# A hybrid decoder step: the samples' index scores two sequences to a product, their top-k on two halves of 128 rows, pages read ahead

## The edit

The samples' index scores take two sequences per product: queries of two stand block-diagonally in QIX, keys of four sequences in 128 rows of KIX, two tiles. The keys come by 32 gathers that GpSimd issues at the start of the recurrence (`index_keys_in`): KROW holds for each of 128 rows its page's row in memory. The sums go to 128 rows: the first 1024 keys of all 64 queries to rows 0 to 63, the rest with the new keys to rows 64 to 127. So SS is 128 rows of 1032, and the 32 rounds run on that; they keep what they find in LIST. `merge` then finds for each query the 256th largest of both halves' sorted lists, shares out ties, and writes the mask from the kept scores KEPT. The loop over groups in VectorE's prompt attention is written out, since rounds go to fixed places of LIST.

SyncE has no index keys to load any more. It loads sequence 0 at once, and `pages_of` reads sixteen page numbers into registers which then serve keys and values; for sequences 3 to 6 that is done ahead of a wait. Values 4 to 6 move from ScalarE to SyncE, keys 7 from SyncE to ScalarE, which reads its 16 numbers before the first exponentials. In the chunk loop the last level leaves out Mb. The core of the diff:

```diff
-                        nc.tensor.matmul(stream(3 * s + 1, s)[:, j, :], Yb[:, q, :], MTb[:, q, :], start=True, stop=True)
-                    for j, q in enumerate(range(4)[qs]):
-                        mm = nc.tensor.matmul(stream(3 * s + 2, s)[:, j, :], MTb[:, q, :], Yb[:, q, :], start=True, stop=True)
+                        mm = nc.tensor.matmul(stream(3 * s + 1, s)[:, j, :], Yb[:, q, :], MTb[:, q, :], start=True, stop=True)
+                    if l < levels - 1:
+                        for j, q in enumerate(range(4)[qs]):
+                            mm = nc.tensor.matmul(stream(3 * s + 2, s)[:, j, :], MTb[:, q, :], Yb[:, q, :], start=True, stop=True)
...
-            for h in range(8):
-                mm = nc.tensor.matmul(ps[0:32, 7, h * TS:(h + 1) * TS], C("ident")[:, 32 * (h % 4):32 * (h % 4) + 32],
-                                      QI[:, h // 4, TP:T], start=True, stop=True)
+            for i in range(2):
+                nc.tensor.matmul(ps[64 * i:64 * i + 64, 6, 0:TS], C("spread")[32:40, :], KW[32:40, TP:T], start=True, stop=True)
+            for i in range(4):
+                for h in range(8):
+                    mm = nc.tensor.matmul(ps[32 * i:32 * i + 32, 7, 16 * h:16 * h + 16], C("ident")[:, 32 * (h % 4):32 * (h % 4) + 32],
+                                          QI[:, h // 4, TP:T].rearrange("p (q b t) -> p b q t", q=2, b=4)[:, i], start=True, stop=True)
...
-                nc.vector.max(T8[0:TS, 0:8], SS).then_inc(S("top"), 1)
-                dve.wait_ge(S("top"), r + (3 * (TOPK_P // 8) + 1))
+                found = LIST[:, 8 * r + 1:8 * r + 9]
+                nc.vector.max(found, SS).then_inc(S("top"), 1)
+                dve.wait_ge(S("top"), 6 * (TOPK_P // 8) + 2 * r + 1)
                 nc.vector.memset(T8[:, 24:25], 0.0)
-                nc.vector.match_replace(SS, T8[0:TS, 0:8], SS, TAKEN).then_inc(S("take"), 1)
-                dve.wait_ge(S("take"), r + (3 * (TOPK_P // 8) + 1))
+                nc.vector.match_replace(SS, found, SS, TAKEN).then_inc(S("top"), 1)
+                dve.wait_ge(S("top"), 6 * (TOPK_P // 8) + 2 * r + 2)
+            def merge():
+                n = TOPK_S
+                o = lambda j: TIES[:, j:j + 1]
+                lo, hi = slice(0, TS), slice(TS, P)
+                link(nc.vector.memset(LIST[:, 0:1], -TAKEN))
+                link(nc.vector.tensor_copy(OTHER[lo, :], LIST[hi, ::-1]))
+                link(nc.vector.tensor_tensor(OTHER[lo, :], OTHER[lo, :], LIST[lo, :], ALU.min))
+                link(nc.vector.tensor_reduce(o(0)[lo], OTHER[lo, :], AX_X, ALU.max))
+                link(nc.vector.tensor_copy(o(0)[hi], o(0)[lo]))
+                link(nc.vector.tensor_scalar(OTHER[:, 0:n], LIST[:, 1:n + 1], o(0), None, ALU.is_gt))
+                link(nc.vector.tensor_reduce(o(1), OTHER[:, 0:n], AX_X, ALU.add))
+                link(nc.vector.tensor_scalar(OTHER[:, 0:n], LIST[:, 1:n + 1], o(0), None, ALU.is_equal))
+                link(nc.vector.tensor_reduce(o(2), OTHER[:, 0:n], AX_X, ALU.add))
+                link(nc.vector.tensor_copy(o(3)[lo], o(1)[hi]))
+                link(nc.vector.tensor_tensor(o(3)[lo], o(3)[lo], o(1)[lo], ALU.add))
+                link(nc.vector.tensor_scalar(o(3)[lo], o(3)[lo], -1.0, float(n), ALU.mult, ALU.add))
+                link(nc.vector.tensor_tensor(o(4)[lo], o(3)[lo], o(2)[lo], ALU.min))
+                link(nc.vector.tensor_tensor(o(5)[lo], o(3)[lo], o(4)[lo], ALU.subtract))
+                link(nc.vector.tensor_copy(o(4)[hi], o(5)[lo]))
+                COUNT = ZR[:, 0:HALF + LS]
+                link(nc.vector.tensor_scalar(SS, KEPT, o(0), None, ALU.is_equal))
+                link(nc.vector.tensor_tensor_scan(COUNT, ones[:, 0:1].broadcast_to([P, HALF + LS]), SS, 0.0, ALU.mult, ALU.add))
+                link(nc.vector.scalar_tensor_tensor(SS, COUNT, o(4), SS, ALU.is_le, ALU.mult))
+                link(nc.vector.scalar_tensor_tensor(SS, KEPT, o(0), SS, ALU.is_gt, ALU.add))
+                nc.vector.tensor_scalar(MASK, SS, -1.0, BIG, ALU.add, ALU.mult).then_inc(S("mask"), 1)
...
             weights_round(sp, LD[1]["k"], 0)
-            sp.wait_ge(S("t_chunk"), 5 * NS)
-            keys_of(sp, 0)
-            values_of(sp, 0)
+            early = pages_of(sp, 0)
+            keys_of(sp, 0, early)
+            values_of(sp, 0, early)
             weights_round(sp, LD[1]["k"], 1)
-            keys_of(sp, 1)
-            values_of(sp, 1)
+            early = pages_of(sp, 1)
+            keys_of(sp, 1, early)
+            values_of(sp, 1, early)
+            early = pages_of(sp, 2)
             sp.wait_ge(S("d_stored"), 48)
-            keys_of(sp, 2)
-            values_of(sp, 2)
+            sp.wait_ge(S("t_chunk"), 10)
+            keys_of(sp, 2, early)
+            values_of(sp, 2, early)
             weights_in(sp, LD[1]["v"])
+            early = pages_of(sp, 3)
             sp.wait_ge(S("out_taken"), LD[1]["v"].o1)
-            keys_of(sp, 3)
+            keys_of(sp, 3, early)
             sp.wait_ge(S("p_masked"), 16 + CREDIT)
-            values_of(sp, 3)
-            for p in (2, 3):
-                sp.wait_ge(S("u_logits"), p - 1)
-                for i in range(2):
-                    keys_of(sp, 2 * p + i)
+            values_of(sp, 3, early)
+            late = {b: pages_of(sp, b) for b in (4, 5, 6)}
+            sp.wait_ge(S("u_logits"), 1)
+            keys_of(sp, 4, late[4])
+            keys_of(sp, 5, late[5])
+            sp.wait_ge(S("u_outmm"), 1)
+            values_of(sp, 4, late[4])
+            values_of(sp, 5, late[5])
+            sp.wait_ge(S("u_logits"), 2)
+            keys_of(sp, 6, late[6])
+            sp.wait_ge(S("u_outmm"), 2)
+            values_of(sp, 6, late[6])
...
+        def pages_of(eng, b):
+            return [page_of(eng, b, g) for g in range(NPG)]
+        def keys_of(eng, b, pages=None):
+            pages = pages or pages_of(eng, b)
             for g in range(NPG):
                 eng.dma_start(KS[b % 4][:, g * PAGE:(g + 1) * PAGE],
-                              a["pool_k"][ds(page_of(eng, b, g), 1)].rearrange("o d n -> (o d) n")).then_inc(S(f"pages{b // 2 % 2}"), 16)
-        def values_of(eng, b):
+                              a["pool_k"][ds(pages[g], 1)].rearrange("o d n -> (o d) n")).then_inc(S(f"pages{b // 2 % 2}"), 16)
+        def values_of(eng, b, pages):
             for g in range(NPG):
                 eng.dma_start(VS[b % 4][:, g, :],
-                              a["pool_v"][ds(page_of(eng, b, g), 1)].rearrange("o n d -> (o n) d")).then_inc(S(f"pv{b // 2 % 2}"), 16)
+                              a["pool_v"][ds(pages[g], 1)].rearrange("o n d -> (o n) d")).then_inc(S(f"pv{b // 2 % 2}"), 16)
+        units = [(q, c) for q in range(2) for c in (0, 2, 1, 3, 4)]
+        width = lambda c: 512 if c < 4 else LS
+        def index_keys_in(pool):
+            nc.gpsimd.memset(QIX, 0.0).then_inc(S("zeroed"), 1)
+            pool.wait_ge(S("b_in"), 96)
+            nc.gpsimd.tensor_scalar(KROW[:, :], KROW[:, :], 32.0, G("lane"), ALU.mult, ALU.add).then_inc(S("t_copy"), 1)
+            pool.wait_ge(S("t_copy"), 1)
+            rows = a["pool_ki"].rearrange("n d k -> (n d) k")
+            for q in range(2):
+                for g in range(NPG):
+                    pool.indirect_dma_start(KIX[q][:, g * PAGE:(g + 1) * PAGE], None, rows,
+                                            bass.IndirectOffsetOnAxis(ap=KROW[:, q * NPG + g:q * NPG + g + 1], axis=0)).then_inc(S("ki_in"), 16)
...
+            def dots(u):
+                q, c = units[u]
+                if u >= 2:
+                    pe.wait_ge(S("t_relu"), 2 * (u - 1))
+                if c == 4:
+                    pe.wait_ge(S("t_copy"), 6)
+                for j in range(2):
+                    r = slice(64 * j, 64 * j + 64)
+                    keys = KIX[q][r, c * 512:(c + 1) * 512] if c < 4 else KN[r, q * LS:(q + 1) * LS]
+                    mm = nc.tensor.matmul(ps[:, 2 * (u % 2) + j, 0:width(c)], QIX[r, q * P:(q + 1) * P], keys, start=True, stop=True)
+                mm.then_inc(S("t_chunk"), 1)
+            def sums(*us):
+                pe.wait_ge(S("t_relu"), 2 * us[-1] + 2)
+                for j in range(2):
+                    for u in us:
+                        q, c = units[u]
+                        h = slice(64 * (c >= 2), 64 * (c >= 2) + 64)
+                        mm = nc.tensor.matmul(ps[h, 4 + c % 2 if c < 4 else 6, 0:width(c)], WB[:, 2 * q + j, :], RL[(2 * u + j) % 8][:, 0:width(c)],
+                                              start=(q == 0 and j == 0), stop=True, skip_group_check=True)
+                        if j == 1:
+                            mm.then_inc(S("t_sum"), 1)
+            pe.wait_ge(S("ki_in"), 16 * 2 * NPG)
+            for u in range(4):
+                dots(u)
+            sums(0, 1)
+            dots(4)
+            dots(5)
+            sums(2, 3)
+            dots(6)
+            dots(7)
+            sums(4)
+            sums(5, 6)
```

(23 more changed lines are left out.)

188 lines of the change are left out of this document (76 added, 112 removed).

## The computation

```python
def indexer_scores(qi, wi, ki):
    s = jax.nn.relu(jnp.einsum('bthd,bld->bthl', qi, ki).astype(jnp.float32))
    return jnp.einsum('bthl,bth->btl', s, wi.astype(jnp.float32) * (H_I ** -0.5 * D_I ** -0.5))

def dsa_sample(q, k_new, v_new, qi, ki_new, wi, pool_k, pool_v, pool_ki, page_table):
    ...
    ki_past = pool_ki[page_table].reshape(B, past, D_I)
    ki_all = jnp.concatenate([ki_past.astype(ki_new.dtype), ki_new], 1)
    score = indexer_scores(qi, wi, ki_all)
    score = jnp.where(jnp.arange(L)[None, None, :] <= qpos[None, :, None], score, -jnp.inf)
    _, idx = lax.top_k(score, topk)
    ...
    return gqa_attend(q, kg, vg, valid)
```

## Where the time went without the edit

| | |
|---|---|
| runs | 2938.38, 2939.85, 2940.04 us |
| profiled execution | 2946.3 us, span 2944.5 us |
| TensorE, matmul | 2414.5 us, 82% |
| VectorE | 1228.7 us, 42% |
| ScalarE | 593.5 us, 20% |
| GpSimd | 260.4 us, 9% |
| granted TensorE clock, mean | 0.872 |
| chain that ended last | TensorE 69%, VectorE 15%, SyncE's queue 6%, issue 4% |
| maxima of the samples' top-k | 73.2 us in 32 |
| replacements of the same | 72.9 us in 32 |

### One profiled run, no edit

The page is one execution under the profiler, slowest core; times in us unless marked ns, Lnnn a source line. Parts: engine busy times, 40 slices in busy tenths (PEclk is TensorE's granted clock), DMA queues, the critical chain, the costliest instruction groups (busy, mean ns, idle before and its releaser), DMA issues.

```text
span 2944.5 us, 40237 instructions
## 1 busy us (share of the span) xinstructions
PE 2414.5 (82%) x15546; PEld 2115.4 (72%) x15546; DVE 1228.7 (42%) x1659; ACT 593.5 (20%) x880; POOL 260.4 (9%) x206
## 2 busy tenths in 40 slices
PE   7965488886789899999999358865647989999997
PEld 7953477776777699999999222244426858999997
DVE  4326644447421443332232566197812224433322
ACT  3111111110200332222121221111112113222221
POOL 0000011110100011110100200000000101111000
PEclk9975798899899999999999655577768999999999
DMA  3210000000343322222211100122132531222221
GB/s 135 85 54 0 0 0 0 0 1 16 111 175 103 123 77 79 85 79 85 87 65 58 52 27 14 51 86 84 35 95 94 202 136 65 79 79 85 85 79 62
DMA packets 89994, 208.26 MB, mean 71 GB/s; under 512 B 11488, under 2 KB 51584, under 8 KB 84384
## 3 DMA queue, kind: packets, MB, share of 16 engines
q1 hardware_dynamic: 74688, 184.67, 18.5%
q0 software_dynamic: 2656, 15.86, 1.4%
q10 hardware_dynamic: 12544, 6.30, 0.7%
HBM read 198.11 MB, written 8.67 MB: 70 GB/s over the span
## 4 chain that ended last, share of the span: by engine, by line
PE 69%; DVE 15%; SPq 6%; issue 4%; ACT 2%; DMA 1%; ACTq 1%; DVEq 0%; POOL 0%; POOLq 0%
PE ps L375 34%; PE ps L1425 10%; PE ps L327 4%; SPq L1903 2%; PE ps L847 1%; PE ps L849 1%; PE ps L842 1%; DVE SC L1801 1%; SPq L1866 1%; DVE SC L1798 1%; PE ps L1179 1%; SPq L1907 1%; PE ps L1119 1%; SPq L1872 1%; PE ps L1161 1%
## 5 line engine op out<-in xcount | busy, mean ns | idle before, releaser
L375 PE MATMUL ps<-split 128*128 128x288 f32 x7632 | 1037.6, 299 | 65.6 <-DVE split L421 40.0
L375 PEld LDWEIGHTS ps<-split 128*128 128x128 f32 x7632 | 1033.6, 191 | 69.0 <-issue 63.7
L388 ACT ACTIVATE split<-ring 128x1024 fp32r<-128x1024 f32 (+1 forms) x191 | 212.0, 1113 | 929.8 <-PE ps L375 686.9
L394 DVE TENSOR_TENSOR split<-ring,split 128x1024 fp32r<-128x1024 f32 (+1 forms) x191 | 247.3, 1296 | 204.9 <-ACT split L388 204.9
L1425 PE MATMUL ps<-hidden_high,split 128*128 128x288 f32 x1408 | 248.5, 299 | 9.3 <-DVE split L394 9.3
L1425 PEld LDWEIGHTS ps<-hidden_high,split 128*128 128x128 f32 x1408 | 209.5, 191 | 9.7 <-issue 9.7
L1425 PE MATMUL ps<-hidden_low,split 128*128 128x288 f32 x704 | 152.8, 299 | 0.0
L327 PE MATMUL ps<-H,ring 128*128 128x288 f32 x512 | 125.0, 406 | 2.4 <-DVE H L336 2.4
L1409 POOL TENSOR_TENSOR PM<-PM,for_constants 128x576 f32<-128x576 f32 x44 | 81.3, 1848 | 496.5 <-ACT PM L1371 496.5
L327 PEld LDWEIGHTS ps<-H,ring 128*128 128x128 f32 x512 | 97.0, 190 | 29.6 <-issue 1.6
L1425 PEld LDWEIGHTS ps<-hidden_low,split 128*128 128x128 f32 x704 | 114.4, 191 | 0.0
(11 more groups left out here) (440 smaller groups left out, 2926.3 us busy)
## 6 DMA issues: line engine op xcount, KB each, us to landing
ring<-in_w_gu SPq DMA_DIRECT2D x88, 512.0 KB, 3.3
ring<-in_w_d SPq DMA_DIRECT2D x32, 704.0 KB, 4.0
PJ<-in_mk SPq DMA_DIRECT2D x12, 1024.0 KB, 7.4
PM<-in_mv SPq DMA_DIRECT2D x12, 1024.0 KB, 7.4
ring<-in_w_ein SPq DMA_DIRECT2D x22, 512.0 KB, 3.4
ring<-in_w_oin SPq DMA_DIRECT2D x17, 512.0 KB, 3.3
ring<-in_w_xk SPq DMA_DIRECT2D x16, 512.0 KB, 3.7
ring<-in_w_xv SPq DMA_DIRECT2D x16, 512.0 KB, 3.9
```

Source lines behind the costliest of these rows:

```text
L375: mm = nc.tensor.matmul(ps[:, 2 * (o % 2) + h, 0:HT], lhsT[:, c % 2, w], rhs[:, kt, h * HT:(h + 1) * HT], start=(kt == 0 and n == 0), stop ...
L388: nc.scalar.activation(g.w_parts[0][:, c % 2, :], ring[:, b % SLOTS, 0:g.kt * P], ACT.Copy).then_inc(S("w_high"), 1)
L394: nc.vector.tensor_tensor(wl[:, c % 2, :], ring[:, (g.g0 + c) % SLOTS, 0:g.kt * P], wh[:, c % 2, :], ALU.subtract)\
```

## On the chip

| | before | after |
|---|---|---|
| median of the runs | 2939.94 us (2938.38 to 2941.6, 4 runs) | 2789.32 us (2784.06 to 2790.19, 4 runs) |
| profiled execution, span | 2946.3, 2944.5 us | 2790.19, 2788.4 us |
| TensorE, matmul | 2414.5 us | 2285.9 us |
| VectorE | 1228.7 us | 1165.1 us |
| GpSimd | 260.4 us | 289.8 us |

What follows compares the result with a forecast made beforehand. Priced as bounds were layer 1's index scores, its two attentions with SyncE's queue, and layer 0's chunk loop. The terms summed to -157.0 us: 2946.3 to 2789.3 profiled, less 6.45 for the median, 2783; range 2757 to 2820.

Steps and rivals of the forecast that it cites:

- no wait for w_xv over 2 us: Sign in the prompt attention: TensorE waits at most 2 us for the weights of w_xv.
- a second wait for keys of about 6: Sign in the samples' attention: TensorE's waits for keys are about 11 and 6 us.
- Chunk loop: Layer 0: the last level's products for Mb and both subtractions go, 1.05 us for each of nine chunks, -9.4.
- Gathers: GpSimd's 32 gathers before the rotary step: hidden within 68.3 us, 2.1 each, at no cost.
- rivals A and B: Late gathers delay the rotary step: A, 3 us each, 2811, chance 0.13; B, from 7.1 each, slower than before, 0.02.
- Operands and index stage: Layer 1's index scores: smaller query copies cost +3.0 us; prompt attention starts at 1821.8 for 1902.67, -80.8.
- Prompt iterations: Prompt attention: half-width top-k rounds, one of two per iteration gaining nothing; 6.4 us for each of four groups, -25.6.
- rival C: Prompt attention: denser TensorE keeps 2.4 GHz, twelve of sixteen iterations gain up to 1.2 us more, 2769; chance 0.15.
- w_xv: Third group of prompt attention: weights arrive 88 us in, TensorE wants them at 90.5, so the wait goes, -13.5.
- Merge: Between prompt and samples' attention: twenty VectorE instructions replace one of 1.22 us, all on the path, +8.7.
- Samples' attention: From TensorE's first product: SyncE's keys come earlier, the end is +85.4 for +124.8 us, -39.4.
- the read's price: SyncE's page-number read: the row's 0.268 us taken over the skill's 600 ns floor, which would make samples' attention -23.

Runs made afterwards that it cites:

- experiment 6: Changed kernel with every gather issued twice, the second 32 behind the landing of the first: 2816.06 us, 27 more.
- experiment 11: Changed kernel with the sums' column blocks in plain order, so successive sums write the same 64 rows: 2784.32 us in 2 runs, within the change's spread.
- Experiment 5: Kernel before the change, with its 32 top-k rounds on 1032 of the 2056 columns: 2920.22 us, ratio 0.9935 to the kernel before.
- Experiments 1: Changed kernel with the first four weights of w_xv issued ahead of sequence 2's pages on SyncE: 2775.4 us, 14 less.
- experiment 4: Changed kernel without the merge, one instruction making the mask from each half's marks: 2788.07 us, no difference.
- experiment 7: Changed kernel with each page number read again directly before each transfer, as in the kernel before: 2848.21 us, 59 more.
- experiment 10: Changed kernel with SyncE's w_xv weights, page reads and sequence 6's keys moved earlier, plus ten TensorE products that nobody reads: 2753.92 us.
- experiment 12: Kernel of experiment 10 with sequence 5's values issued by GpSimd instead of SyncE, page numbers read ahead: 2752.72 us.

## Looking back

### Why the prediction was right

The measured 2789.3 lies 6 from the forecast and in its range. The sum for the profiled execution, 2789.3, met 2790.2; the step from there to the median did not hold: the profiled execution of before lay 6.45 above its median, that of after 0.9. That the sum is so close is partly luck: two stages gained 8.0 and 0.5 us more than forecast, three 5.6, 1.0 and 0.9 less, and the rest of the kernel took 1.9 longer. Two of the prediction's own signs failed, no wait for w_xv over 2 us (11.2) and a second wait for keys of about 6 (10.7).

- Chunk loop, -9.4: -8.4 in the trace, 8 to 10 over the runs. Right.
- Gathers, no cost under 2.1 us each: 1.25 each, and experiment 6 shows the limit at its place. The way in which rivals A and B price a late GpSimd, what exceeds the cover comes on top, held there (24.8 us by the rule, 25.1 in the trace); their conditions, 3 us and 7.1 us a gather, didn't come about.
- Operands and index stage, +3.0 and -80.8: -78.3 for -77.8. VectorE was the bound as forecast. Up to where VectorE is free the operands cost 2.0 for 3.0, and behind it the stage gained 80.3 for 80.8. The products themselves were mis-sized, 33 us forecast and 18 measured: "32 of 0.96" took no account of pairs on different halves of the array. It is hidden by 39 us of VectorE's work. The Trainium skill has it (TensorE: Matmul & The Clock Gate, "Part 3: Packing small matmuls — row/col tiling"), that products at different places of the array run concurrently; experiment 11 agrees, 0.49 for 0.91 us.
- Prompt iterations, -25.6: the step that failed in its mechanism. Without the waits for w_xv the sixteen blocks went from 218.4 - 14.9 = 203.5 us to 171.2 - 11.2 = 160.0, 43.5 less. The step held TensorE's memory product at 5.41 us and let only VectorE's second round shrink. Experiment 5 shows that a TensorE which stands less for VectorE is granted 0.83 to 0.87 for 0.76 and does the same products in 29 to 31 us for 35. This is rival C, which was priced at 14 and gave 18. How the 18 divide between the clock and VectorE's own part was not measured by itself: TensorE's busy time fell by 11 us in two groups, which gained 8.7 more than the step had.
- w_xv, -13.5: the other failed step, by its end "TensorE wants them at 90.5". SyncE's side was nearly right, 90.9 in for 88. TensorE wanted them at 1906.83 - 11.24 - 1815.97 = 79.6, because of the step before. So the wait fell by 3.7 only. The two errors belong together: SyncE is released by the fourth block and delivers 54 us later, and what blocks five to eight gain is waited away. The 54 are 3.7 more than the step's 50.6, since the pages took 50.8 for 47. Experiments 1 and 5 show it from both sides. Together the two steps had -39.1 and gave -47.1.
- Merge, +8.7 on the path: +9.6 by the row, but experiment 4 takes it out and gains nothing that its runs can tell. The step counted the merge on the path and gave SyncE its 9 us of lead in the next term; in sum that was right, as a price of the merge it was not.
- Samples' attention, -39.4: -33.8. The mechanism was right and the transfers' size off. Counted from TensorE's first product, the keys of 4 and 5 start at +24.6 for +21 and are done at +42.3 for +37, the values at +58.8 for +50.4, and the fourth pair starts at +70.0 for +60.5. The reads took 26.6 for 26; it was "0.50 for a transfer of keys, 0.42 for one of values" that measured 0.55 and 0.51, and SyncE's start that came 1.7 later. From the fourth start on it went 3.6 faster than the 24.6 forecast. The first pair's products at 1.2 GHz weren't in the sum either, and cost nothing, since the third waits for its keys.
- Of the read's price the row decided rightly: 0.267 us, and experiment 7 a page of 1.08. The Trainium skill's floor of 600 ns for a tensor_load (DMA: Bandwidth & Descriptors, "Latency and other measured facts") isn't seen here. It is the row that speaks against it, not the period of 1.09, as the prediction has it: 0.6 and 0.333 make 0.93 and would fit in.
- Slips of the sum: 60.5 + 24.6 is 85.1 and not 85.4, and the operands' bounds of -1.3 to +3.8 leave out the 1.7 us that the copying cost before; less that they are -3.0 to +2.1. Neither moves the forecast by over 0.3 us or its range by over 2.

### What to carry to other kernels

A queue that issues in order is a bound of its own. Note for each wait on it which engine releases it, how long its list runs from there and who waits at the end; time that an engine gains in between is lost (15.7 of 21.5 us in experiment 5), and a step that "costs" time there may be free (the merge). Look for where the queue stands idle and move register reads there; here that and one moved round of weights were worth 28 us.

When a change takes VectorE's work from a stretch in which TensorE waits for it, price TensorE's products at 2.4 GHz as well as at the level that the trace shows.

### What the runs showed of the hardware

- An indirect gather of 128 rows costs GpSimd 0.95 us, 1.25 from one to the next, where a plain issue takes 0.53; beside a VectorE instruction over 2304 columns with two SBUF inputs it ends 0.83 us after that (four cases, 0.82 to 0.83), and beside a reciprocal of 14.55 us it isn't held.
- GpSimd's rotary step holds VectorE in turn: the scalar_tensor_tensor over 2304 columns takes 3.69 us in the change, from 1680.22 on, where GpSimd works until 1681.50 beside it, and 2.56 in experiment 6, where only gathers run.
- Float32 products on different halves of the array's rows, or of its columns, run in pairs: 0.49 us each over 512 columns, against 0.91 to 0.96.
- TensorE is at 1.2 GHz already when the prompt's attention ends: the granted clock is 0.50 from 1983 to 1987, and the last block's output takes 2.88 us, the same shape four blocks earlier 1.59. Six extra products behind it didn't bring 2.4 GHz back in time: the next attention's first products took 1.98 us in experiment 10 and in experiment 12.
